# Leaving out four constant turns of TensorE behind each of six of its pauses, in a two-block float32 transformer kernel

### What is the reference?

```python
def first_block(x, c, ...):
    h = layer_norm(x)
    for l in range(DEPTH):                       # DEPTH = 2
        ...
        y = mixer(u, w_in[l], ...)               # z = u @ w_in: q, k, v, ... 1024 -> 10256 columns
        h = layer_norm(DN_ALPHA * h + g1 * y, ln1_g[l], ln1_b[l])
        u = h * (1.0 + sc2) + sh2
        y = swiglu(u, w1[l], w3[l], w2[l])       # (silu(u @ w1) * (u @ w3)) @ w2
        h = layer_norm(DN_ALPHA * h + g2 * y, ln2_g[l], ln2_b[l])
    return h
```

### What was edited?

At the six places the wait stays and the four transposes behind it go: 24 transposes in all. The four other uses of `turn_idle` stay, and so does its code.

```diff
@@ first block, tensor(pe), the fifth "qk" chunk of a layer
                     if i == 4:
                         pe.wait_ge(s_used, done(("v", 4 * l + 3)))
-                        turn_idle(pe, bank(step), ident, 4)
                     project(step, (u_hi, u_lo))
@@ first block, tensor(pe), "w2"
                     if i == 0 and kt == 0:
                         pe.wait_ge(s_used, done(("w3", N + 1)))
-                        turn_idle(pe, MB[3], ident, 4)
                     for n in range(KT):
```

### What did one profiled run look like?

The page is one execution under the profiler, slowest core; times in us unless marked ns, Lnnn a source line. Parts: engine busy times, 40 slices in busy tenths (PEclk is TensorE's granted clock), DMA queues, the critical chain, the costliest instruction groups (busy, mean ns, idle before and its releaser), DMA issues.

```text
span 1925.7 us, 37216 instructions
## 1 busy us (share of the span) xinstructions
PE 1876.5 (97%) x15630; PEld 1795.4 (93%) x15630; DVE 1419.0 (74%) x2600; ACT 1047.9 (54%) x1665; POOL 23.1 (1%) x36
## 2 busy tenths in 40 slices
PE   6999999999999999999999999999999999999998
PEld 5999999999999999999999988889999988899998
DVE  7887686778768887777766568896766689867665
ACT  3664565454446745654544434765655456656554
POOL 0100000000002000000000000000000000000000
PEclk7999999999999999999999999999999999999999
DMA  8556645458654565546465534332655344325552
GB/s 324 197 197 239 219 165 209 175 219 299 256 212 145 192 233 206 207 163 215 183 239 193 206 140 176 110 114 87 235 193 194 131 155 149 113 88 197 197 192 93
DMA packets 52770, 358.98 MB, mean 186 GB/s; under 512 B 5995, under 2 KB 8651, under 8 KB 9980
## 3 DMA queue, kind: packets, MB, share of 16 engines
q1 hardware_dynamic: 52476, 356.54, 51.5%
q10 hardware_dynamic: 128, 0.07, 0.0%
HBM read 355.41 MB, written 1.08 MB: 185 GB/s over the span
## 4 chain that ended last, share of the span: by engine, by line
PE 85%; DVE 8%; ACT 4%; issue 1%; DMA 1%; SPq 0%; DVEq 0%; ACTq 0%
PE projected L488 40%; PE projected L1584 19%; PE mixed L488 8%; PE mixed L1584 6%; DVE cth L2055 1%; DVE cacc L2055 1%; DMA w_mod<-in_first_ada_dram 1%; PE projected L1638 1%; PE mixed L1804 1%; PE mixed L1737 1%; PE mixed L1710 1%; PE mixed L568 1%; PE mixed L581 1%; PE mixed L648 1%; PE mixed L1726 1%
## 5 line engine op out<-in xcount | busy, mean ns | idle before, releaser
L405 DVE TENSOR_TENSOR w_lo<-raw,w_hi 128x1024 fp32r<-128x1024 f32 x340 | 408.6, 1226 | 181.5 <-ACT w_hi L774 180.1
L774 ACT ACTIVATE w_hi<-raw 128x1024 fp32r<-128x1024 f32 x338 | 349.5, 1058 | 282.0 <-PE projected L488 221.2
L488 PE MATMUL projected<-u_hi,w_hi 128*128 128x256 f32 x1728 | 483.9, 280 | 2.7 <-DVE u_lo L993 2.7
L488 PE MATMUL projected<-u_lo,w_hi 128*128 128x256 f32 x1728 | 478.2, 277 | 0.0
L488 PE MATMUL projected<-u_hi,w_lo 128*128 128x256 f32 x1728 | 478.1, 277 | 0.0
L488 PEld LDWEIGHTS projected<-u_hi,w_hi 128*128 128x128 f32 x1728 | 324.7, 188 | 7.1 <-issue 6.2
L488 PEld LDWEIGHTS projected<-u_lo,w_hi 128*128 128x128 f32 x1728 | 324.9, 188 | 0.0
L488 PEld LDWEIGHTS projected<-u_hi,w_lo 128*128 128x128 f32 x1728 | 324.8, 188 | 0.0
L1526 DVE TENSOR_TENSOR w_lo<-raw,w_hi 128x1024 fp32r<-128x1024 f32 x200 | 241.2, 1224 | 100.2 <-ACT w_hi L1886 100.2
L1886 ACT ACTIVATE w_hi<-raw 128x1024 fp32r<-128x1024 f32 x200 | 207.6, 1059 | 116.4 <-PE projected L1584 99.3
L1584 PE MATMUL projected<-u_hi,w_hi 128*128 128x256 f32 x960 | 267.8, 279 | 3.2 <-DVE w_lo L1526 3.2
(11 more groups left out here) (409 smaller groups left out, 3845.4 us busy)
## 6 DMA issues: line engine op xcount, KB each, us to landing
raw<-in_stream_dram SPq DMA_DIRECT2D x324, 1024.0 KB, 4.9
w_mod<-in_first_ada_dram SPq DMA_DIRECT2D x8, 1024.0 KB, 14.9
band<-bias_rows SPq DMA_DIRECT2D x1, 3072.0 KB, 13.7
x<-in_xT_dram SPq DMA_DIRECT2D x1, 1024.0 KB, 4.8
out_dram<-uf SPq DMA_DIRECT2D x4, 256.0 KB, 2.5
tri<-in_tri_dram SPq DMA_DIRECT2D x2, 384.0 KB, 4.1
c<-in_c_dram SPq DMA_DIRECT2D x1, 512.0 KB, 6.5
mask<-in_mask_dram SPq DMA_DIRECT2D x1, 384.0 KB, 25.5
```

The lines of the kernel that those rows point to most:

```text
L405: eng.tensor_tensor(part(w_lo, step, half), raw_half(step, half), part(w_hi, step, half).bitcast(F32), ALU.subtract).then_inc(s_lo_dve, 1)
L488: m = pe.matmul(out, a, b, start=start and n == 0, stop=stop and n == 2, **kw)
L774: act.activation(part(w_hi, step, half), raw_half(step, half), ACT.Copy).then_inc(s_hi, 1)
```

### How long did it take before?

| what | value |
|---|---|
| time, median of 3 runs | 1928.18 us (1928.1 to 1929.62) |
| the profiled execution's own time | 1927.84 us |
| its span, first to last instruction | 1925.7 us |
| TensorE matmul busy | 1876.5 us, 97% |
| VectorE busy | 1419.0 us, 74% |
| ScalarE busy | 1047.9 us, 54% |
| mean granted TensorE clock | 0.994 |
| TensorE's share of the chain that ended last | 85% |

### What was predicted before the run?

TensorE, busy 97% of the span, was taken to bound the kernel at all six places. Six savings of 0.41 us give 2.5 us, so 1928.2 - 2.5 = 1925.7 us, with a range of 1923.2 to 1936 us.

### Did it help?

The edit hardly moved the run time (+0.31%).

| | before | after |
|---|---|---|
| median | 1928.42 us (12 executions) | 1932.06 us (12 executions) |
| lowest to highest | 1927.71 to 1929.62 us | 1926.39 to 1945.16 us |
| ratio of the means | 1 | 1.0031, 95% interval 1.0019 to 1.0043 |
| profiled execution, its own time / span | 1927.84 / 1925.7 us | 1926.39 / 1924.6 us |

On average over these twelve the change costs 0.3%, where 0.13% less was forecast. The executions fall into steps: one at 1926.39, six from 1931.65 to 1932.19, four from 1937.39 to 1938.57, and one at 1945.16 us. The profile shown next is of the lowest of them, so it holds the gain of the change and none of its loss.

A forecast was written before the change was run, and what follows sets the result against it.

The forecast's parts named there:

- The saving: At the six pauses, without the turns the next product starts 0.41 us earlier; six places give 2.5 us.
- The step that failed: Behind the six pauses: the pause alone suffices for the better product rate, as products restarted by themselves at another wait.
- Its second reason: Ahead of most of the six pauses TensorE's product rate is already the better one; no size of its own.
- the rival: Four feed-forward stretches behind a pause, about 150 us each, run at the lower rate: 16 us more, about 1942 us; slower 0.22.
- The other side: Without turns, all four feed-forward stretches behind a pause take the lower rate, about 1942 us; slower by over 0.2% had 0.22.

### Why was the prediction wrong: the saving was right, but the turns behind a pause are what holds TensorE at its better rate?

**The saving.** The prediction took 0.41 us off each of six places, 2.5 us in all. Right: the distance across a pause fell from 0.74 to 0.33 us at a second-block pause and from 0.81 to 0.43 us at the first `w2` pause, and the lowest executions of the changed kernel took 1925.64 to 1926.53 us against 1928.4 to 1928.6 us before (medians), 1.9 to 3.0 us less; 1925.7 us was forecast.

**The step that failed.** The prediction saw that the float32 products run at two rates, and asked whether the pause or the turns set the better one. It concluded that the pause alone suffices, because at one other wait, of 1.33 us, the products restarted without turns and reached the better rate. One restart in one trace shows what can happen, not what always happens. Its second reason, that TensorE comes to most of the pauses at the better rate anyway, does not protect it either: at the fourth feed-forward pause an execution of the changed kernel came at 0.113 us a product and left at 0.118.

**The size of the rival.** The prediction priced four slow stretches at 16 us, 4 us each, from averages of 0.117 and 0.114 us over two stretches of products. The first of these averages holds both rates: in the kernel before, the products run at the better rate up to 64.06 us and at the lower one from there, as the chain from 66 us on shows:

```profile
65.99 8.01 PE projected L488 x68
```

8.01 / 68 = 0.1178 us, and the better rate is 0.1133. A slow stretch costs 6.1 to 6.5 us, so four would cost 24 to 26 us and the kernel would take about 1950 us (an estimate, 1925.7 + 4 x 6.1), not 1942.

**The main cause.** Behind four of the six pauses (at the first `w2` chunk of each layer of the first block and the second `wg` chunk of each layer of the second) lies a feed-forward stretch of about 160 us. The four turns behind such a pause put TensorE on its better rate. With the pause alone, the rate in these four stretches is no longer settled and differs between executions of the same program: 0.1133 or 0.1178 us a product, held to the end of the stretch. A slow stretch costs 6.1 to 6.5 us (in two executions of the same changed kernel the fourth stretch took 167.68 and 174.18 us, with TensorE busy throughout and the granted clock at 1.00, the 2.4 GHz level, in both). Over the 22 executions of the changed kernel 5 lie at 1925.6 to 1926.5 us, 12 one step higher, 4 two steps and 1 three steps: (12 + 8 + 3) / 22 = 1.05 steps an execution, some 6.3 us lost on average against 2.5 us saved. That is 3.8 us; the means of the 22 (1932.4 us) and of before (1928.5 to 1928.9 us) differ by 3.5 to 3.9 us. The loss depends on the draw: the mean of the first twelve executions is 0.3% above the kernel before, that of the ten others 0.05%, within its interval of no change.

With the turns put back at these four places alone all ten executions took 1927.03 to 1928.66 us: the scatter goes with those 16 instructions. In its trace TensorE came to the first `w2` pause at 0.1178 us a product and left the turns at 0.1133, with the same first distances behind them (0.21, 0.12, then 0.113 us) as in the kernel before, where it came at 0.1133. In these traces pause and turns together made the rate behind them independent of the rate ahead.

In the two traces of the changed kernel only the fourth stretch was seen at the lower rate, in one of them; that the others take part follows from the two and three steps of longer executions. The two whole executions differ by 6.0 us and not by 6.5, because some 15 us ahead of the second `w2` pause ran at 0.118 us a product in the shorter one and at 0.114 in the longer: pieces outside the four stretches vary as well, by less.

**The other side.** The prediction named this as its rival, with all four stretches slow at 1942 us, and gave slower 0.22. It took it as all or nothing, though its range, up to 1936 us, left room for one or two slow stretches. By the executions it is about one stretch in four (1.05 of 4), in some executions none and in one three, and the highest one seen, 1945.16 us, lies outside the range.

**What the turns need.** Of what was tried, only one sequence gave the better rate in every stretch and execution seen: pause (TensorE drained), then turns, then products. The pause without turns scatters (1925.6 to 1945.2 us). Turns without the pause are worse (1940.7 to 1945.5 us; in the profiled execution three of the four stretches are slow, all three entered from the better rate, and the fourth was entered from the lower rate and left at the better one). Pause and turns with one more wait behind them are worst (1944.6 to 1957.5 us). With neither pauses nor turns it was 1932.4 to 1946.5 us. Two wide constant products behind the pause, 0.37 us longer at each place than the turns, gave 1931.6 us with all four stretches at the better rate and then 1938.1 to 1939.2 us. So work done behind the pause is not enough, and a longer delay is not either: with the same turns, and the engine drained once more behind them (0.30 us), the effect is lost in two of the four stretches of the profiled execution. An empty delay of the length of the turns was not tried, so it is not excluded that the moment of the restart decides.

**What stays open.** Why TensorE keeps one of two distances for 160 us is not in the records. Weight loads and products of both rates start within 0.01 us of one another, which is as fine as the timeline goes. The Trainium skill ("TensorE: Matmul & The Clock Gate", section "Back-to-back issue gap") has the sustained spacing of load and matmul pairs set by both operations, pipelined through a reorder window. The formula of the same section of the Trainium skill, for the isolated gap of a warm matmul, gives an estimate of 109 ns at 256 columns, where these traces have 113 and 118 ns; the measured rates decide here. That the two rates are two ways in which loads and products can interlock is a guess that no run here shows. How many turns are needed, and whether their being 128 columns wide or transposes matters, was not tried one by one.

### What carries over to other kernels?

Where a float32 product stream is the bound, measure the distance between starts of neighbouring products stretch by stretch: 4% can hide in it while the engine is 100% busy at full clock with no waits. An instruction that only occupies an engine can be what fixes its rate, so before removing one look at several executions, not at one profile; here the one profiled execution was the best of twelve and looked like a clean gain. If times come in equal steps, look for a stretch that has two lengths.

### What was not expected of the hardware?

- TensorE runs the same stream at 0.1133 or 0.1178 us a product, at a granted clock of 1.00 in both, and holds either for a whole stretch of 160 us. Where a drained TensorE restarts without the turns, the choice differs between executions of one program.
- The rate can change with no gap in the stream, at the switch from moving to stationary weights: with neither pauses nor turns it went from 0.1134 to 0.1178 us at 86.4 us. In the kernel before, and in each of the other traces, the three switches of this kind near 53, 64 and 75 us took it from 0.1178 to 0.1133, back to 0.1178 and to 0.1133 again.
- A drained engine can leave the lower rate (0.1179 us ahead of the first feed-forward pause, 0.1133 behind it, without turns) as well as enter it (0.113 ahead of the fourth, 0.118 behind it).
- A wait placed behind the turns, 0.69 us from the first turn to the first product instead of 0.38, took the time from 1928.5 to a median of 1948.7 us.
